# Expert weights in blocks of 2 MB with 16 KB per partition, in a ring of six places

## The edit

Blocks of 2 MB take the place of blocks of 1 MB: 12 loads per expert for 24. A partition holds four neighbouring rows of gate or up (two of down), one run of 16 KB in memory, so the k steps take every fourth row of a group of 512, and the tokens, the gains and the shifts are picked in that order; rows of down go by twos, and the transposes of the hidden values follow. The ring has six places: two filled early, three in the arena, one more. The place behind the constants is no longer used. The last expert's down still comes in eight loads of 1 MB with 4 KB runs, two to a place, each with a semaphore of its own.

```diff
-EARLY = 5
+EARLY = 2
...
-    wide = [I[n].rearrange("l e (q p c) n -> p (l e q) (c n)", p=P, c=2) for n in ("exp_w_gate", "exp_w_up")]
-    tall = I["exp_w_down"].rearrange("l e (q p) n -> p (l e q) n", p=P)
...
+    wide = [I[n].rearrange("l e (q p c) n -> p (l e q) (c n)", p=P, c=4) for n in ("exp_w_gate", "exp_w_up")]
+    tall = I["exp_w_down"].rearrange("l e (q p c) n -> p (l e q) (c n)", p=P, c=2)
+    return lambda e, n: wide[n % 2][:, e * 4 + n // 2] if n < 8 else tall[:, e * 4 + n - 8]
+def last_rows(I, half, q):
+    return I["exp_w_down"].rearrange("l e (q p c) n -> p (l e q) c n", p=P, c=2)[:, (N_EXP - 1) * 4 + q, :, half * 1024:(half + 1) * 1024]
...
-                    for j, src in enumerate((gain[:, 1], modT[:, 3 * KC:4 * KC, :])):
-                        for c in range(2):
-                            chosen = C("ident").rearrange("p (m c) -> p c m", c=2)[:, c]
-                            for half in range(2):
-                                cols = ps[7][64 * half:64 * half + 64, 64 + 2 * KC * j:64 + 2 * KC * (j + 1)].rearrange("p (q c a) -> p c q a", c=2, a=2)[:, c]
-                                pe.matmul(cols, chosen,
-                                          src.rearrange("p (q h) a -> p h q a", h=2)[:, half], start=True, stop=True)
+                    for c in range(4):
+                        chosen = C("ident").rearrange("p (m c) -> p c m", c=4)[:, c]
+                        for j, src in enumerate((gain[:, 1], modT[:, 3 * KC:4 * KC, :])):
+                            for h in range(4):
+                                cols = ps[7][32 * h:32 * h + 32, 64 + 2 * KC * j:64 + 2 * KC * (j + 1)].rearrange("p (q c a) -> p c q a", c=4, a=2)[:, c]
+                                pe.matmul(cols, chosen, src.rearrange("p (q h) a -> p h q a", h=4)[:, h], start=True, stop=True)
...
-    HOME = 2 * KC * T // 2048
-    RING, NS = HOME + 7, 24
-    UPS = 16
+    HOME = 2 * KC * T // 4096
+    RING, NS = HOME + 3, 12
+    UPS = 8
...
-                    dst = w[g % RING].rearrange("p (c n) -> p c n", c=2) if n >= UPS and e == LAST else w[g % RING]
-                    sp.dma_start(dst, rows(e, n)).then_inc(loaded[g % RING], 16)
+                    if n >= UPS and e == LAST:
+                        for i in range(2):
+                            at = 2 * (n - UPS) + i
+                            dst = w[g % RING][:, i * 2048:(i + 1) * 2048].rearrange("p (c n) -> p c n", c=2)
+                            sp.dma_start(dst, last_rows(I, at // 4, at % 4)).then_inc(S(f"last_loaded{at}"), 16)
+                    else:
+                        sp.dma_start(w[g % RING], rows(e, n)).then_inc(loaded[g % RING], 16)
...
-                    halves = [arrived(e, 2 * kk + j) for j in range(2)]
-                    for c in range(2):
-                        k = 2 * kk + c
+                    if kk % 2 == 0:
+                        halves = [arrived(e, kk + j) for j in range(2)]
+                    for c in range(kk % 2 * 2, kk % 2 * 2 + 2):
+                        k = kk // 2 * 4 + c
...
-                                if (c, b) == (1, 1):
+                                if (c, b) == (3, 1):
                                     mm.then_inc(S("exp_used"), 1)
```

More of the change, by code:

```diff
@@ L166, in program @@
             acc = sb(ffn, "x_sum", [P, KC * T])
-            w_early = sb(ffn, "w_early", [P, EARLY - 1, 2048])
+            w_early = sb(ffn, "w_early", [P, EARLY, 4096])
             late = dict(paired=sb(ffn, "paired", [P, 2, KC, 2]), gates=sb(ffn, "gates", [P, D // 2]), gfin=sb(ffn, "gfin", [P, D]), shifts=sb(ffn, "shifts", [P, 48]),
@@ L1749, in _ @@
             end(PAIRS - 1)
-EARLY = 5
-def early_slots(w_early, cst):
-    at = CONST["blk"][0]
-    return [w_early[:, n] for n in range(EARLY - 1)] + [cst[:, at:at + 2048]]
+EARLY = 2
 def expert_rows(I):
-    wide = [I[n].rearrange("l e (q p c) n -> p (l e q) (c n)", p=P, c=2) for n in ("exp_w_gate", "exp_w_up")]
-    tall = I["exp_w_down"].rearrange("l e (q p) n -> p (l e q) n", p=P)
[L1767 to L1775, removed]
+    wide = [I[n].rearrange("l e (q p c) n -> p (l e q) (c n)", p=P, c=4) for n in ("exp_w_gate", "exp_w_up")]
[3 more added lines that the diff above has]
+    return I["exp_w_down"].rearrange("l e (q p c) n -> p (l e q) c n", p=P, c=2)[:, (N_EXP - 1) * 4 + q, :, half * 1024:(half + 1) * 1024]
 def project_out(nc, I, O, table, S, sb, ps, cst, par, modT, gain, xT, C, mixed, paired, gates, gfin, w_early, acc, sums, shifts, xtok):
@@ L1814, in _ @@
             for n in range(EARLY):
-                sp.dma_start(early_slots(w_early, cst)[n], block(0, n)).then_inc(S("early_loaded"), 16)
+                sp.dma_start(w_early[:, n], block(0, n)).then_inc(S("early_loaded"), 16)
             sp.wait_ge(S("gfin_loaded"), 16)
@@ L1944, in experts @@
     with ExitStack() as st:
-        more = sb(st, "w_exp", [P, RING - HOME - EARLY, 2048])
-        w = early_slots(w_early, cst) + [arena[:, n * 2048:(n + 1) * 2048] for n in range(HOME)] + [more[:, n] for n in range(RING - HOME - EARLY)]
+        more = sb(st, "w_exp", [P, RING - HOME - EARLY, 4096])
+        w = [w_early[:, n] for n in range(EARLY)] + [arena[:, n * 4096:(n + 1) * 4096] for n in range(HOME)] + [more[:, n] for n in range(RING - HOME - EARLY)]
         picked = sb(st, "picked", [P, KC, PACK * SLOTS + PAD])
@@ L2044, in tokens @@
             def tokens(t, k):
-                return xtok[:, t, (k // 2) * 2 * P:(k // 2 + 1) * 2 * P].rearrange("p (m c) -> p c m", c=2)[:, k % 2]
+                return xtok[:, t, (k // 4) * 4 * P:(k // 4 + 1) * 4 * P].rearrange("p (m c) -> p c m", c=4)[:, k % 4]
             def scatter(e, i):
@@ L2094, in turn @@
                     for f in range(4):
-                        mm = pe.transpose(ps[2 + b][:, f * ROWS:(f + 1) * ROWS], gu[:, b, f * P:(f + 1) * P], C("ident", 0, ROWS)[:, 0:ROWS])
+                        mm = pe.transpose(ps[2 + b][:, f * ROWS:(f + 1) * ROWS], gu[:, b].rearrange("r (q m c) -> r q c m", q=2, c=2)[:, f // 2, f % 2], C("ident", 0, ROWS)[:, 0:ROWS])
                     mm.then_inc(S("gu_T"), 1)
@@ L2103, in down @@
                         pe.wait_ge(S("hid"), 2 * e + f // 4 + 1)
-                    wd = arrived(e, UPS + f)
+                    if f % 2 == 0:
+                        wd = arrived(e, UPS + f // 2)
                     for b in range(2):
@@ L2107, in down @@
                             n = 2 * b + j
-                            mm = pe.matmul(ps[4 + b][COLS[j], :], hid[:, f], wd[:, n * 512:(n + 1) * 512], start=(f == 0), stop=(f == 7))
-                    mm.then_inc(S("exp_used"), 1)
+                            mm = pe.matmul(ps[4 + b][COLS[j], :], hid[:, f], wd[:, f % 2 * 2048 + n * 512:f % 2 * 2048 + (n + 1) * 512], start=(f == 0), stop=(f == 7))
+                    if f % 2:
+                        mm.then_inc(S("exp_used"), 1)
                     if f == 4:
@@ L2120, in down_halves @@
                     for q in range(4):
-                        wd = arrived(e, UPS + 4 * b + q)
+                        at = 4 * b + q
+                        pe.wait_ge(S(f"last_loaded{at}"), 16)
+                        wd = w[(e * NS + UPS + at // 2) % RING][:, at % 2 * 2048:(at % 2 + 1) * 2048]
                         for c in range(2):
@@ L2127, in down_halves @@
                                 mm = pe.matmul(ps[4 + b][COLS[j], :], hid[:, f], wd[:, c * 1024 + j * 512:c * 1024 + (j + 1) * 512], start=(f == 0), stop=(f == 7))
-                        mm.then_inc(S("exp_used"), 1)
+                        if q % 2:
+                            mm.then_inc(S("exp_used"), 1)
                         if (b, q) == (0, 2):
@@ L2305, in _ @@
                         added(LAST, 0, 6)
-                    dve.wait_ge(S("exp_used"), (e + 1) * NS if b or e < LAST else e * NS + UPS + 4)
+                    dve.wait_ge(S("exp_used"), (e + 1) * NS if b or e < LAST else e * NS + UPS + 2)
                     V.tensor_tensor(outs[:, b], ps[4 + b][:], gates[:, b * 512:(b + 1) * 512], ALU.mult).then_inc(S("outs"), 1)
```

## The program it belongs to

```python
def expert_choice_ffn(h, p):
    ...
    cap = EC_CAPACITY * n_tok // N_EXPERTS        # 16 context and 32 latent tokens per expert
    aff = jax.nn.softmax((t @ p["router_w"]).astype(jnp.float32), axis=-1)
    gate, idx = lax.top_k(aff.T, cap)
    xs = t[idx]
    hid = jax.nn.silu(jnp.einsum("ecd,edf->ecf", xs, p["exp_w_gate"])) * jnp.einsum("ecd,edf->ecf", xs, p["exp_w_up"])
    out = jnp.einsum("ecf,efd->ecd", hid, p["exp_w_down"]) * gate[..., None].astype(t.dtype)
    y = jnp.zeros_like(t).at[idx.reshape(-1)].add(out.reshape(-1, dm).astype(t.dtype))
```

## Where the time went without the edit

| what | value |
|---|---|
| time, median of 3 | 2285.6 us |
| profiled execution: time, span | 2284.89 us, 2283.2 us |
| TensorE busy | 2114.5 us, 93% |
| VectorE, ScalarE, GpSimd busy | 836.1, 401.8, 157.8 us |
| mean granted clock of TensorE | 0.981 |
| read from HBM | 586.86 MB |
| issue to landing of an expert block of 1 MB (median by place) | 23.8 to 26.5 us |

### Profiler output for the unedited kernel

One profiled execution on the slowest core, in us unless ns is written; L12 is line 12 of the kernel. 1 busy time (PEld: TensorE's weight loads), 2 busy tenths in 40 slices (PEclk: granted clock), 3 DMA queues, 4 the chain that ended last, 5 costly groups with the idle time before them and its releaser, 6 DMA issues. The chain is left out here.

```text
span 2283.2 us, 38517 instructions
## 1 busy us (share of the span) xinstructions
PE 2114.5 (93%) x16493; PEld 1074.5 (47%) x16493; DVE 836.1 (37%) x1833; ACT 401.8 (18%) x809; POOL 157.8 (7%) x188
## 2 busy tenths in 40 slices
PE   5799999999999999999999889999998998999886
PEld 2355555456666666666666543334322432243222
DVE  2234443535566656656541122222222222222123
ACT  2122222212332233223101110001000100010002
POOL 0000111101011001101101100000000000000000
PEclk9899999999999999999999989999999999999998
DMA  9965999932111121211213499999999999999996
GB/s 386 352 193 182 344 346 347 328 80 60 52 50 44 42 54 41 53 43 40 67 53 109 160 383 420 422 422 422 422 422 423 421 422 423 422 422 422 423 422 266
DMA packets 238577, 594.00 MB, mean 260 GB/s; under 512 B 24893, under 2 KB 165463, under 8 KB 185559
## 3 DMA queue, kind: packets, MB, share of 16 engines
q1 hardware_dynamic: 221015, 524.61, 60.2%
q0 software_dynamic: 17408, 67.11, 7.6%
HBM read 586.86 MB, written 4.82 MB: 259 GB/s over the span
## 5 line engine op out<-in xcount | busy, mean ns | idle before, releaser
L1231 PE MATMUL bank<-arena,w_rkv 128*128 128x384 f32 x736 | 271.7, 502 | 4.4 <-ACT raw_rkv L1468 4.4
L2084 PE MATMUL bank<-arena,picked 128*64 128x512 f32 x928 | 254.7, 604 | 16.7 <-DMA arena<-exp_w_up 13.3
L2286 DVE TENSOR_TENSOR x_sum<-x_sum,bank 128x512 f32<-128x512 f32 x180 | 115.6, 684 | 313.8 <-PE bank L2064 313.8
L2084 PE MATMUL bank<-w_early,picked 128*64 128x512 f32 x640 | 183.3, 612 | 7.4 <-DMA w_early<-exp_w_up 6.4
L1231 PEld LDWEIGHTS bank<-arena,w_rkv 128*128 128x128 f32 x736 | 130.1, 189 | 89.7 <-issue 17.4
L832 PE MATMUL bank<-arena,w_xz 128*128 128x384 f32 x448 | 155.0, 494 | 0.0
L2084 PEld LDWEIGHTS bank<-arena,picked 128*64 128x64 f32 x928 | 76.4, 138 | 155.1 <-issue 154.8
L2173 ACT COPY gu<-bank 112x512 f32<-112x512 f32 x32 | 17.2, 588 | 640.2 <-PE bank L2084 640.2
L2084 PE MATMUL bank<-w_exp,picked 128*64 128x512 f32 x328 | 114.4, 603 | 8.3 <-DMA w_early<-exp_w_up 4.7
L1203 POOL TENSOR_TENSOR WI<-WX,cst 128x384 f32<-128x384 f32 x80 | 81.0, 1028 | 592.1 <-DVE WX L1673 385.2
L832 PEld LDWEIGHTS bank<-arena,w_xz 128*128 128x128 f32 x448 | 81.7, 190 | 77.6 <-issue 28.5
(11 more groups left out here) (439 smaller groups left out, 2900.5 us busy)
## 6 DMA issues: line engine op xcount, KB each, us to landing
w_ada<-w_ada POOLq DMA_DIRECT2D x64, 1024.0 KB, 8.7
arena<-exp_w_down SPq DMA_DIRECT2D x60, 1024.0 KB, 24.2
arena<-exp_w_up SPq DMA_DIRECT2D x58, 1024.0 KB, 25.6
arena<-exp_w_gate SPq DMA_DIRECT2D x58, 1024.0 KB, 26.3
w_early<-exp_w_up SPq DMA_DIRECT2D x41, 1024.0 KB, 24.6
w_early<-exp_w_down SPq DMA_DIRECT2D x40, 1024.0 KB, 24.9
w_early<-exp_w_gate SPq DMA_DIRECT2D x39, 1024.0 KB, 26.3
w_ada<-w_ada SPq DMA_DIRECT2D x32, 1024.0 KB, 11.2
```

The lines of the kernel that those rows point to most:

```text
L1231: mm = pe.matmul(ps[feed_bank(i)][:, 0:T], spare[:, n] if first else w[:, m % 3, n % 8], hT[:, n % KC], start=(n % KC == 0), stop=(n % KC ...
L2084: mm = pe.matmul(ps[b][COLS[j], :], picked[:, k, at:at + 64], halves[j][:, c * 1024 + b * 512:c * 1024 + (b + 1) * 512], start=(k == 0), s ...
L2286: V.tensor_tensor(y, y if e else x, ps[(LAST_BANKS[i // 2 % 3] if e == LAST else 6) + i % 2][:], ALU.add).then_inc(S("added"), 1)
```

## A guess before measuring

The prediction took the DMA engines, streaming 16 experts of 24 MB at 422 GB/s, to bound the kernel from the 1304th microsecond. Added costs of +12.5 us and -16 us for packets gave net -3.5 us: 2282 us, range 2270 to 2298.

## On the chip

Change in run time: +2.0%.

The changed kernel takes 2330.4 us (median of 4 runs, 2330.22 to 2332.81) against 2284.9 us before (median of 4): a ratio of 1.0198, 95% interval 1.0179 to 1.0216. Its profiled execution has a span of 2328.6 us.

A forecast was written before the change was run, and what follows sets the result against it.

The forecast's parts named there:

- Small gaps behind the three later picks: DMA engines in the expert stage, after the three later token picks: small idle gaps, +1 us together.
- The gap at the opening: Start of the expert stage: first place returns after two k-step groups, not one; gap grows 5.2 us, 1.8 return, +3.4.
- One more MB to stream: Expert stage: two early places hold 4 MB where five held 5, so one more MB must stream, +2.5 us.
- TensorE has 3.6 us more to do at the end: End of the expert stage: the last pair carries four k steps, leaving TensorE 3.6 us more work without data waits.
- The 24 extra small matmuls: Small matmuls on TensorE for the gains and shifts, 24 more of them: about +2 us.
- Half of the packets: Expert weight transfers: some 1,500 fewer packets per engine at an estimated 12 ns each, worth -18 us, taken as -16.
- The rival named beside the forecast: Expert stream: 8 KB packets already reach the memory path's rate, 16 KB gives nothing back, 2298 us; slower overall had 0.28.

## Review

### Why the prediction was wrong

The forecast was 2282 us (2270 to 2298), and 2330.4 us was measured. The main cause is the pick of tokens, which stands before every fourth expert. The new row order makes its weight loads take every fourth float of the token matrix, 329 ns each for 205 before, and the time from the pick's first matmul to the next expert's first grows from 14.8 to 23.4 us. The ring of six places of 2 MB, whose first place comes back only after two more groups of k steps, can't bridge that: at the first of three picks no load is issued for 31.7 us, and the DMA engines lose 11 to 13 us at each. With the token matrix stored so that these loads take neighbours, and nothing else changed but how that matrix is written and added back, the kernel took 2291.1 us: 39.3 of the 45.5 us of loss are gone.

Neither half does it alone. The same row order in the old ring of thirteen places of 1 MB cost 12.5 us (2298.1 us), and 2 MB blocks without slow loads and with 8 KB packets cost 15.7 us over twelve places of 1 MB (2303.6 for 2287.9). Both together, with 8 KB packets, cost 52.9 us (2340.8 for 2287.9), some 25 more than the two by themselves: the pause and the wait for the first place add up, and only what the ring can't cover shows as a gap.

The Trainium skill bears on the first half: "SBUF — State Buffer" (section "Door 1: The DMA port swizzle") says that this memory has lines of 16 bytes and that at least two hits on a line are needed for full bandwidth. The pick's loads agree: with every second float, two of a line, a load takes 205 ns, with neighbours 201, with every fourth, one of a line, 329. Other loads agree less well: where the change makes the transposes of the hidden values take every second float, a load takes 212 ns for 141 before.

Point by point:

- Small gaps behind the three later picks, 1 us together. This is the step that failed. The pick was taken to be as long as before; its operands' step had changed and was not priced. And the ring was taken to bridge it: even with the pick short again, 2291.1 us, this ring lost 4.4, 3.7 and 3.3 us at the three picks, some ten times that 1 us. With the long pick, by the rate of the 100 us around each pick (379, 373 and 371 GB/s of 428) the three gaps are 11.4, 12.9 and 13.3 us, 38 us in all.
- The gap at the opening grows by 5.2 us, of which 1.8 come back, +3.4 us. Too small for the same reason. The first pick is spread over the first groups of k steps, so the second group ended at 1335.8 and not at 1332.1, and the next ones came later too. The first 96 us move 334 GB/s for 388: some 12 us. With the pick's loads taking neighbours they move 360, although the stage opens 3.3 us later there.
- One more MB to stream, +2.5 us. Right in kind: with that place, the one of 1 MB behind the constants, alone given up the kernel took 2287.9 us against 2283.6, an interval of 2 to 7 us.
- TensorE has 3.6 us more to do at the end. The profiles agree in size: between the end of the weights' transfers and TensorE's last down matmul lie about 11 us after and 8 before. But a version that loads the last expert in smaller pieces gained nothing that could be told from noise, so this is not shown.
- The 24 extra small matmuls, about 2 us. Wrong: the expert stage opened at 1304.34, before at 1304.57.
- Half of the packets, worth -18 us and taken as -16. Right in mechanism, too large. With 8 KB packets put back alone the rate of full stretches fell from 428 to 421 GB/s and the time grew by 10.4 us; with the gaps mostly closed, by 12.5. At 422 and 428 GB/s a MB takes 2.485 and 2.450 us; over the four packets fewer per engine that is 8.7 ns each, for the 12 that a line through the mean of all small packets gave. Over the 384 MB of the experts it is 13 us.

By these rows the loss is about 38 at the picks, 12 at the opening, 2.5 for the place and 3 at the end, less 13 for the packets: an estimate of 42 us, for 45.5 measured.

The rival named beside the forecast, that nothing is given back and the time is 2298 us, is not what happened: the packets gave back most of what they were to give, and the loss came from a third place.

One version beats both kernels: with the token matrix stored in the order of the picks and a seventh place of 2 MB, made from two tiles of 8 KB per partition, the time is 2277.4 us, a ratio of 0.9970 (0.9958 to 0.9981) to the kernel before. With the last expert's pairs also in halves it is 2275.6 us, 0.9961 (0.9949 to 0.9974).

### What to carry to other kernels

A new order of rows in memory is paid for by whoever reads along it: look up every operand whose step changes, not only the transfers, and price its loads. A ring that feeds transfers must hold more than the longest stretch in which its consumer gives nothing back, and that stretch includes the work until the first release after a pause; larger blocks come back later and so lengthen it. Giving one place back earlier is little help if the next is as late: with the fourth pair loaded in halves into the first pair's places the kernel took 2326.4 us, and after 4 MB the DMA engines waited again.

### What the runs showed of the hardware

In the pick, weight loads of 128 x 128 floats from the same tile take 201 ns with neighbouring elements, 205 with every second and 329 with every fourth (means of 256 loads each). They overlap: four in a row take 0.53, 0.55 and 1.03 us. So every second element costs nothing that counts there, and every fourth nearly doubles the time of a row of loads. The pause for the whole pick follows: 14.8 us with every second, 23.4 with every fourth, 14.5 with neighbours.

The 329 ns don't depend on TensorE's clock. With every fourth float, a load takes 329 ns in five microseconds at a granted clock of 0.50 (1.2 GHz) and 330 in eight at 1.00 (2.4 GHz). With every second, it takes 196 ns at 1.00 and 331 at 0.50, at the opening of the kernel before.

A step of two isn't free everywhere. The loads of the transposes of the hidden values took neighbours before; with rows of down by twos they take every second float. Here is the kernel before, then the changed one:

```profile
L2095 PEld LDWEIGHTS bank<-cst,gu 112*128 112x128 f32 x128 | 12.6, 141 | 26.7 <-ACT gu L2173 25.2
...
L2091 PEld LDWEIGHTS bank<-cst,gu 112*128 112x128 f32 x128 | 16.7, 212 | 25.3 <-ACT gu L2174 25.3
```

With only the rows of gate and up reordered, they take 140. Why the pick's loads take 201 ns even with neighbours, and these 141, is not shown.

Larger packets raise the rate of a stream that keeps all 16 DMA engines busy: 410 GB/s with 4 KB, 421 or 422 with 8 KB and 428 with 16 KB.
